# Hybrid encoder on eight cores: the carried state's decay factors raised in the first phase and loaded for each tile

## The chip, the cores and the metric

The kernel runs on all eight cores of one Trainium2 chip. Each core has one stream of 4096 new frames and four streams of 64 further frames, 4352 positions in all, and no core talks to another. The time of an execution is that of its slowest core, in microseconds of the device. A core has five queues of instructions that run side by side: TensorE (PE), VectorE (DVE), ScalarE (ACT), GpSimd (POOL) and SyncE (SP), which here only issues DMAs. Semaphores order them.

## What is computed

One layer: a norm, one input projection to 5648 columns, two token mixers side by side, one output projection, a residual add and a last norm. The change is in the second mixer, a state space recurrence of 16 heads, evaluated in chunks (the kernel takes chunks of 128 positions, one tile, where the reference has 64; the sum is the same). Cut to what matters:

```python
a_cum = jnp.cumsum(dt * a, axis=2)                  # within the chunk
l_dec = jnp.exp(where(causal, a_cum[l] - a_cum[s], -inf))
y_diag = einsum('bclsg,bclsge,bcsgep->bclgep', cb, l_dec, xdt)
states = einsum('bclgn,bclge,bclgep->bcgepn', bm, exp(a_cum[-1:] - a_cum), xdt)
def step(h, inp):                                   # from chunk to chunk
    s, d = inp
    return h * d[..., None, None] + s, h
y_off = einsum('bclgn,bcgepn,bclge->bclgep', cm, h_in, jnp.exp(a_cum))
y = y_diag + y_off
y = rms_norm((y + xs * d_skip) * silu(z), norm_w)
```

The factor `exp(a_cum)` in `y_off`, one number for each head and position, is "the decay factor of the carried state". It multiplies what the state from before the tile gives to the tile's outputs.

## The kernel before

**First phase** (0 to about 700 us of the trace). Nine blocks `m` of 512 positions (the last has 256), each in eight steps `h`. TensorE projects x, g and u (line 656) into four PSUM slots, a ring, and four times in a block the v columns of the next block (lines 627 and 628). ScalarE copies x out (lines 788 and 796), VectorE runs the convolution over it (line 969) and gates u (line 1002), and each frees a ring slot. At `h == 1` VectorE makes the sums over positions, at `h == 3` the TensorE turns the sums and their companions so that heads lie on partitions (`pe_agT`, `AG4` -> ring slot), and `dve_split(m)` (lines 889 to 896) writes them as pairs of bf16, high part and rest, into `Vag`. At `h == 6` ScalarE runs `act_cluster(m + 1)` (lines 747 to 763), all of the block's Exp and Ln in one go, between its Silu work. At `h == 7` SP runs `sp_ag(m)` (lines 1115 to 1125): for each pair of tiles one store of the rows to `agd` in DRAM and two to `rd`. Behind it in SP's order come the stores of the convolved x (line 1229) and, at `h == 0` of the next block, the load of `xT` with a transpose (line 1201), on which the v projection of that block waits.

**Second phase**, the scan (from about 713 us). 34 tiles of 128 positions, tile `t`. All orders are written out by hand, one loop for each queue. In `decay(t, g, b)` (line 1469) four matmuls of 512 columns make the exponents of the decay inside a tile, `lexp(t, g)` (line 1632) raises them. TensorE's order in iteration `t` (lines 1584 to 1611) is: `cb(t+1)`, `decay(t+1, 0)`, `inner(t, 0)`, `decay(t+1, 1)`, `out_a(t-1, 0)`, `decay(t+1, 2)`, `decay(t+1, 3)`, for 4 <= t < 32 two z blocks (`z_block`, line 1449: 16 matmuls of 512 columns, of 256 columns for t >= 28), `inner(t, 1)`, `expo(t+1)`, `out_a(t-1, 1)`, `gram(t-1)`, `state(t)`, `out_b(t-1)`. The decay matmuls use two PSUM halves in turn, so the third waits for the first `lexp`, the fourth for the second.

`expo(t)` (line 1479) is the part that the change removes: eight matmuls with the 0/1 matrix `sel` as weights and the rows `VA` as the moving operand. They spread each head's exponent, the sum of the bf16 pair, over that head's 64 partitions, in `P`, the two halves of PSUM `R0`. `eexp(t)` (line 1638) raises both halves to `Et[t % 2]` in f32, and `y_half` (line 1719) on VectorE multiplies with it (line 1725). `P` is also where the z blocks and `state` write.

ScalarE's order in iteration `t` (lines 1690 to 1716) is: four `lexp(t+1)`, for 4 <= t < 32 two Silu of the z blocks (line 1630), `eexp(t+1)`, `rstd2(t-1)` (Ln and Exp of one column, lines 1657 and 1658, behind a wait for `diag_ready`), `state_copy(t+1)` (line 1651), `final(t-2)` (lines 1663 to 1667). Loads of ScalarE's function tables are not written in the kernel; they are put in where the function needs one. VectorE's order in iteration `t` is: `cb_mask`, `y_half(t, 0)`, `add_a`, `m_half`, `y_half(t, 1)`, `m_half`, `add_a`, `diag(t-1)` (which ends with `diag_ready`, line 1764), `state_add(t)`, two `add_b(t-1)` (line 1756; they need `rstd2`'s result).

SP issues the loads of the scan in the order of lines 1861 to 1906: at the start weights `Wo` (4 MB), `aT`, `xT`, a row over all partitions (`nf_bc`, line 1877), `XR`, then in each iteration `sp_rows`, `sp_rfl` (the `rd` rows that `decay` needs, line 1189), `sp_half`, `sp_aT` and so on.

## Time and profile before

| | us |
|---|---|
| median of 3 runs (1272.77 to 1275.61) | 1275.02 |
| the profiled execution | 1276.3 |
| its span, slowest core (5) | 1275.2 |
| spans of the eight cores | 1263.3 to 1275.2 |
| TensorE busy | 1142.2 (90%) |
| VectorE busy | 874.4 (69%) |
| ScalarE busy | 730.8 (57%) |
| GpSimd busy | 440.9 (35%) |
| granted TensorE clock, all cores | 0.965 to 0.969 |
| HBM traffic of the core | 187.7 MB, 147 GB/s |

The page of the profile has the span in 40 slices, 32 us each. Each digit is a tenth of the slice; PEclk is the granted clock of TensorE.

```profile
PE   4857999699999999999969589999999999999865
DVE  2554887678788787868875468666777677667643
ACT  5244657347373736454635436777777777777532
PEclk9978999899999999999979789999999999999998
DMA  8999465744535361414472856565656575655332
```

Slices 22 and 23 are the passage from the first phase to the second. In rows of a timeline the columns are: start, length, engine, line of the kernel, operation, what it writes and reads, how often, and in brackets how long the engine was idle before it and what ended that. A busy engine is not by itself the one that sets the time; which wait ends last is read from the timelines.

### The profile page before, as it was taken

What the parts mean: (1) busy time and instruction counts of PE and PEld (TensorE: products, weight loads), DVE (VectorE), ACT (ScalarE), POOL (GpSimd) and SP (SyncE); (2) the same over time, 40 slices, a digit from 0 to 9 for tenths busy, and PEclk for the clock granted to TensorE, in tenths of its full rate; (3) what the DMA queues carried; (4) which work ended last, traced back from release to release, by engine and by line L of the source; (5) the groups of instructions that cost most, each with busy time, mean ns of one, the idle gap of its engine ahead of it and who ended that gap; (6) DMA issues with size and microseconds to landing.
All of it is one profiled execution on the core that took longest, in us unless ns stands there. A gap on an engine that the chain in (4) does not pass through costs nothing.

```text
span 1275.2 us, 23786 instructions; the slowest of 8 cores (1263.3 to 1275.2 us)
## 1 busy us (share of the span) xinstructions
PE 1142.2 (90%) x7112; PEld 588.0 (46%) x7112; DVE 874.4 (69%) x1359; ACT 730.8 (57%) x1280; POOL 440.9 (35%) x338
## 2 busy tenths in 40 slices
PE   4857999699999999999969589999999999999865
PEld 3433444244444444444446244555555555555543
DVE  2554887678788787868875468666777677667643
ACT  5244657347373736454635436777777777777532
POOL 4211313214232323224452214444444444445242
PEclk9978999899999999999979789999999999999998
DMA  8999465744535361414472856565656575655332
GB/s 238 165 168 181 122 170 134 145 148 129 162 103 160 101 189 62 145 58 124 126 178 74 256 136 171 144 182 141 185 142 176 153 180 153 157 155 171 104 116 83
DMA packets 211739, 187.70 MB, mean 147 GB/s; under 512 B 83129, under 2 KB 185101, under 8 KB 209502
## 3 DMA queue, kind: packets, MB, share of 16 engines
q1 hardware_dynamic: 195918, 174.64, 48.2%
q0 software_dynamic: 15696, 11.54, 7.8%
q8 instruction: 61, 1.00, 0.3%
q14 instruction: 64, 0.52, 0.2%
HBM read 112.44 MB, written 69.36 MB: 143 GB/s over the span
## 4 chain that ended last, share of the span: by engine, by line
PE 64%; DVE 12%; issue 8%; ACT 6%; DMA 5%; SPq 4%; POOL 1%; DVEq 0%; ACTq 0%; POOLq 0%
PE R L656 15%; PE MO L1554 9%; PE MO L1545 9%; DVE acc L969 7%; PE R L1454 7%; PE R L627 4%; PE R L628 4%; PE R L1475 3%; DMA XF<-xp 2%; PE R L1506 2%; PE R L1516 2%; PE R L1487 1%; PE R L1563 1%; PE R L1527 1%; PE R L1535 1%
## 5 line engine op out<-in xcount | busy, mean ns | idle before, releaser
L969 DVE SCALAR_TENSOR_TENSOR acc<-raw,cst,acc 128x512 f32<-128x512 bf16 (+1 forms) x324 | 280.1, 870 | 73.0 <-ACT raw L796 34.0
L656 PE MATMUL R<-xT,Wx 128*128 128x512 bf16 (+1 forms) x864 | 192.7, 371 | 10.5 <-ACT raw L796 8.7
L1101 POOL TENSOR_TENSOR aTr<-mx,ug 128x512 bf16<-128x512 f32 (+1 forms) x72 | 87.1, 1209 | 325.0 <-DVE mx L1009 324.9
L1853 POOL TENSOR_TENSOR XR<-XR,nf_bc 128x1024 f32<-128x1024 f32 x34 | 80.0, 2354 | 287.2 <-ACT XR L1667 287.2
L656 PE MATMUL R<-xT,Wg 128*128 128x512 bf16 (+1 forms) x576 | 132.0, 373 | 17.4 <-DVE ug L1002 12.4
L656 PE MATMUL R<-xT,Wu 128*128 128x512 bf16 (+1 forms) x576 | 131.0, 371 | 8.3 <-DVE ug L1002 8.3
L1545 PE MATMUL MO<-Wo,aT 128*128 128x512 bf16 x544 | 129.9, 382 | 0.0
L1554 PE MATMUL MO<-Wo,bT 128*128 128x512 bf16 x544 | 124.8, 383 | 0.6 <-DVE XR L1749 0.6
L656 PEld LDWEIGHTS R<-xT,Wx 128*128 128x128 bf16 x864 | 80.8, 98 | 95.0 <-issue 17.8
L788 ACT ACTIVATE acc<-R,cst 128x512 f32<-128x512 f32 (+1 forms) x108 | 81.5, 755 | 72.5 <-PE R L656 69.1
L769 ACT COPY VS<-R 128x1024 f32<-128x1024 f32 x34 | 34.3, 1014 | 147.0 <-PE R L628 147.0
L1725 DVE TENSOR_TENSOR ye<-R,Et 128x512 f32<-128x512 f32 x68 | 47.0, 691 | 101.2 <-PE R L1516 101.2
L627 PE MATMUL R<-Wv,xT 128*128 128x512 bf16 x272 | 104.3, 383 | 9.0 <-DMA xT<-hd 8.7
L628 PE MATMUL R<-Wv,xT 128*128 128x512 bf16 x272 | 104.6, 385 | 0.0
L1454 PE MATMUL R<-xT,Wv 128*128 128x512 bf16 (+1 forms) x480 | 101.6, 365 | 0.0
L656 PEld LDWEIGHTS R<-xT,Wg 128*128 128x128 bf16 x576 | 55.9, 100 | 79.8 <-issue 23.1
L1636 ACT ACTIVATE Mt<-R 128x512 bf16<-128x512 f32 x136 | 73.6, 590 | 28.3 <-PE R L1475 27.7
L656 PEld LDWEIGHTS R<-xT,Wu 128*128 128x128 bf16 x576 | 56.6, 99 | 71.7 <-issue 11.3
L1829 POOL TENSOR_TENSOR hTf<-hTf,cdp 128x1024 f32<-128x1024 f32 x32 | 73.0, 2280 | 28.0 <-ACT hTb L1651 27.6
L1554 PEld LDWEIGHTS MO<-Wo,bT 128*128 128x128 bf16 x544 | 53.2, 98 | 61.1 <-issue 3.8
L1743 DVE TENSOR_TENSOR Mt<-Mt,CBm 128x1024 bf16<-128x1024 bf16 x68 | 69.0, 1016 | 11.2 <-ACT Mt L1636 11.1
L1545 PEld LDWEIGHTS MO<-Wo,aT 128*128 128x128 bf16 x544 | 49.7, 98 | 56.3 <-issue 2.7
(247 smaller groups left out, 2003.3 us busy)
## 6 DMA issues: line engine op xcount, KB each, us to landing
XF<-xp SPq DMA_DIRECT2D x32, 512.0 KB, 5.1
XR<-xp SPq DMA_DIRECT2D x32, 512.0 KB, 4.1
yp<-XR SPq DMA_DIRECT2D x32, 512.0 KB, 2.7
actd<-actb SPq DMA_DIRECT2D x96, 128.0 KB, 1.9
aT<-atd SPq DMA_DIRECT2D x17, 512.0 KB, 4.6
xtd<-xT SPq DMA_DIRECT2D x8, 1024.0 KB, 6.8
atd<-aTr SPq DMA_DIRECT2D x64, 128.0 KB, 3.8
xT<-xtd SPq DMA_DIRECT2D x8, 1024.0 KB, 6.6
```

Of the source, the lines that this page charges most:

```text
L627: nc.tensor.matmul(P[:, 0:512], lhsT=lh, rhs=Wv[:, kk, 0:512], start=(kk == 0), stop=(kk == 7))
L628: ins = nc.tensor.matmul(P[:, 512:1024], lhsT=lh, rhs=Wv[:, kk, 512:1024], start=(kk == 0), stop=(kk == 7))
L656: ins = nc.tensor.matmul(P[:, 0:T], lhsT=W[:, kk, c * 128:(c + 1) * 128], rhs=X[:, kk, 0:T], start=(kk == 0), stop=(kk == 7))
L788: nc.scalar.activation(out=acc[:, p % 3, 0:T], in_=P, func=AF.Identity, scale=cwb[:, p, 3:4], bias=cwb[:, p, 4:5])
L969: ins = nc.vector.scalar_tensor_tensor(out=A, in0=src, scalar=cwb[:, p, k:k + 1], in1=A, op0=ALU.mult, op1=ALU.add)
L1101: aT_ready.inc(nc.gpsimd.tensor_tensor(out=aTr[h % 4][:, 0:T], in0=mx[:, h % 2, 0:T], in1=ug[h % 2][:, 0:T], op=ALU.mult))
L1454: ins = nc.tensor.matmul(B[b][:, 0:T], lhsT=Wz[:, k, zb * 128:(zb + 1) * 128], rhs=xT[xb][:, k, 0:T], start=(k == 0), stop=(k == 7))
L1545: ins = nc.tensor.matmul(O[c], lhsT=aT[f % 2][:, k, 128 * r:128 * r + 128], rhs=Wo[:, k, c * 512:(c + 1) * 512], start=(k == 0), stop=(k = ...
L1554: ins = nc.tensor.matmul(O[c], lhsT=bT[t % 2][:, k, :], rhs=Wo[:, 8 + k, c * 512:(c + 1) * 512], start=(k == 0), stop=(k == 7))
L1636: L_ready.inc(nc.scalar.activation(out=Mt[t % 2][:, 512 * g:512 * g + 512], in_=R1[:, b * 512:b * 512 + 512], func=AF.Exp))
L1829: hdec_ready.inc(nc.gpsimd.tensor_tensor(out=v3(hTf[hf_][:], 64), in0=v3(hTf[hf_][:], 64), in1=cd.unsqueeze(2).to_broadcast([128, 16, 64]) ...
L1853: fin_ready.inc(nc.gpsimd.tensor_tensor(out=XR[(t - 2) % 3][:], in0=XR[(t - 2) % 3][:], in1=nf_bc[:], op=ALU.mult))
```

## The change

In the first phase `dve_split` also copies the turned sums from PSUM to a new f32 buffer `Ef`. ScalarE raises the 16 rows of `a_cum` in it, for each pair of tiles, at the end of `act_cluster` (`act_erows`), and SP stores them to a new DRAM array `ed`, four small DMAs for each block behind those of `sp_ag` (two for the last block, which is raised and stored in the scan's first iterations). In the second phase `expo` and `eexp` are gone, with `sel`, `VA` and the load of `VA`'s rows. `sp_E(t)` loads `Et[t % 2]` instead: two DMAs, each 4 KB of DRAM read once for every one of 64 partitions, 512 KB for a tile. `y_half` waits for these. The first two tiles' loads stand ahead of the second half of `Wo` at the scan's start. The others are issued an iteration ahead, behind a wait for the VectorE operation that has last read the buffer. The diff, without declarations and the smaller edits of semaphore counts:

```diff
+            if M > 0:
+                act_erows(M - 1)
+        def act_erows(m):
+            act.wait_ge(ag_ready, m + 1)
+            for q in range(ntil(m) // 2):
+                ins = nc.scalar.activation(out=Ef[64 * q:64 * q + 16, :], in_=Ef[64 * q:64 * q + 16, :], func=AF.Exp)
+            Er_ready.inc(ins)
...
@@ dve_split
             dve.wait_ge(st_ag, ST_AG * m)
+            nc.vector.tensor_copy(out=Ef[0:w, :], in_=P)
...
@@ sp_ag
-                st_ag.inc(nc.sync.dma_start(out=agd[:, 512 * m + 256 * q:512 * m + 256 * q + 256], in_=V))
+                st_ag.inc(nc.sync.dma_start(out=agd[32:64, 512 * m + 256 * q:512 * m + 256 * q + 256], in_=V[32:64]))
...
+            if m < 8:
+                sp_erows(m)
+        def sp_erows(m):
+            sp.wait_ge(Er_ready, m + 1)
+            for q in range(ntil(m) // 2):
+                for a in range(2):
+                    st_ag.inc(nc.sync.dma_start(out=ed[4 * m + 2 * q:4 * m + 2 * q + 2, a].rearrange("i k t -> k i t"),
+                                                in_=v3(Ef[64 * q + a:64 * q + 16:2, :], 128)))
...
@@ sp_rows
-                sp.wait_ge(E_full, 2 * (2 * f - 2))
...
-            ld_rows[s].inc(nc.sync.dma_start(out=VA[s], in_=agd[0:32, tk]))
...
@@ pe_scan
-            def expo(t):
-                f, r = t // 2, t % 2
-                pe.wait_ge(ld_rows[f % 2], 32 * (f // 2 + 1))
-                pe.wait_ge(sel_set, 1)
-                for b in range(2):
-                    pe.wait_ge(*read_P[b])
-                    for q in range(4):
-                        k = 4 * b + q
-                        ins = nc.tensor.matmul(P[b][:, q * 128:(q + 1) * 128], lhsT=sel[:, k * 128:(k + 1) * 128],
-                                               rhs=VA[f % 2][:, 128 * r:128 * r + 128], start=True, stop=True)
-                    E_full.inc(ins)
-                    read_P[b] = (E_ready, 2 * t + b + 1)
...
-                if t + 1 < 34:
-                    expo(t + 1)
...
@@ act_scan
-            def eexp(t):
-                for b in range(2):
-                    act.wait_ge(E_full, 2 * t + b + 1)
-                    act.wait_ge(yoe_ready, max(0, 2 * (t - 1)))
-                    E_ready.inc(nc.scalar.activation(out=Et[t % 2][:, 512 * b:512 * b + 512], in_=R0[:, b * 512:b * 512 + 512], func=AF.Exp))
...
-            eexp(0)
+            act_erows(8)
             state_copy(0)
...
-                if t + 1 < 34:
-                    eexp(t + 1)
                 if 1 <= t < 35:
                     rstd2(t - 1)
...
@@ dve_scan
-                dve.wait_ge(E_ready, k + 1)
+                dve.wait_ge(ld_E[t % 2], 32 * (t // 2 + 1))
...
@@ sp_scan
+            def sp_E(t):
+                if t >= 2:
+                    sp.wait_ge(yoe_ready, 2 * (t - 1))
+                sp.wait_ge(st_ag, ST_AG * (t // 4 + 1) if t < 32 else ST_AG * 8 + 48 + 32)
+                for a in range(2):
+                    ld_E[t % 2].inc(nc.sync.dma_start(out=Et[t % 2][64 * a:64 * a + 64, :],
+                                                      in_=ed[t, a].rearrange("k t -> (k t)").partition_broadcast(64)))
             sp_wo(0)
             sp_wo(1)
             sp_aT(0)
+            sp_E(0)
+            sp_E(1)
             sp_wo(2)
...
+                if 1 <= t and t + 1 < 34:
+                    sp_E(t + 1)
+                if t == 2:
+                    sp_erows(8)
```

## Rows read from the trace of the kernel before

**Rows 1.** Stretch of the scan: us, busy of each engine (instructions), PEclk, DMA share, GB/s.

```profile
900.00:1000.00 100.00, 99.30 (x683) 50.79 (x683) 68.62 (x110) 74.36 (x124) 45.68 (x21) 1.00 0.60 167
```

**Rows 2.** Timeline of VectorE, tile to tile: start us, length us, engine, line, tiles, count.

```profile
937.34 0.69 DVE L1725 TENSOR_TENSOR ye<-R,Et 128x512 f32<-128x512 f32 x1 [2.98 <-PE R L1516]
...
941.20 0.28 DVE L1764 TENSOR_REDUCE sB<-dgj 128x1 f32<-128x128 f32 x1
...
952.45 0.69 DVE L1725 TENSOR_TENSOR ye<-R,Et 128x512 f32<-128x512 f32 x1 [2.97 <-PE R L1516]
```

**Rows 3.** Timeline of ScalarE, the same tile.

```profile
934.62 1.28 ACT L1630 ACT_TABLE_LOAD   x1 [0.91 <-PE R L1454]
...
937.62 1.28 ACT L1642 ACT_TABLE_LOAD   x1 [0.62 <-PE R L1487]
...
941.58 0.30 ACT L1657 ACTIVATE sB<-sB,cst 128x1 f32<-128x1 f32 x1 [1.57 <-DVE sB L1764]
...
942.23 1.22 ACT L1651 CAST hTb<-hTf 128x512 bf16<-128x512 f32 x2
...
946.33 1.07 ACT L1636 ACTIVATE Mt<-R 128x512 bf16<-128x512 f32 x2
```

**Rows 4.** Timeline of all engines, PEld weight loads too: before the fourth decay matmul.

```profile
947.51 0.10 PEld L1475 LDWEIGHTS R<-XF 128*128 128x128 bf16 x1 [0.36 <-issue]
```

**Rows 5.** Timeline of TensorE, the same tile: `expo` and what follows.

```profile
937.10 0.61 PE L1487 MATMUL R<-VS,sel 32*128 32x128 bf16 x8
937.64 1.90 PE L1545 MATMUL MO<-Wo,aT 128*128 128x512 bf16 x8
```

**Rows 6.** Groups by line, ScalarE: table loads, count, total us, mean ns, idle before.

```profile
L1630 ACT ACT_TABLE_LOAD x28 | 35.9, 1283 | 23.1 <-PE R L1454 22.9
```

**Rows 7.** Timeline of VectorE at half-length z blocks: from one tile to the next.

```profile
1148.26 0.69 DVE L1725 TENSOR_TENSOR ye<-R,Et 128x512 f32<-128x512 f32 x1 [1.28 <-PE R L1516]
...
1161.89 0.69 DVE L1725 TENSOR_TENSOR ye<-R,Et 128x512 f32<-128x512 f32 x1 [1.43 <-PE R L1516]
```

**Rows 8.** Timeline of ScalarE around a half-length z block.

```profile
1145.24 1.09 ACT L1636 ACTIVATE Mt<-R 128x512 bf16<-128x512 f32 x2 [0.33 <-PE R L1475]
1146.45 1.28 ACT L1630 ACT_TABLE_LOAD   x1
1147.75 0.66 ACT L1630 ACTIVATE xh<-R 128x256 bf16<-128x256 f32 x2
```

**Rows 9.** Timelines at a block boundary of the first phase: ScalarE, VectorE, TensorE.

```profile
366.18 0.76 ACT L788 ACTIVATE acc<-R,cst 128x512 f32<-128x512 f32 x1
...
367.53 7.30 DVE L969 SCALAR_TENSOR_TENSOR acc<-raw,cst,acc 128x512 f32<-128x512 bf16 x6 [1.53 <-ACT raw L796]
...
375.58 1.89 PE L656 MATMUL R<-xT,Wu 128*128 128x512 bf16 x8 [1.11 <-DVE ug L1002]
```

**Rows 10.** Timeline of SP's queue there: two row stores of the first phase.

```profile
374.41 1.03 SPq L1125 DMA_DIRECT2D rd<-VagA  x2
```

**Rows 11.** Waits of TensorE from 200 to 270 us.

```profile
PE R L627 <- DMA xT<-hd: 8.7, 1, 8.7
```

**Rows 12.** Timeline of ScalarE at the last block boundary.

```profile
645.95 0.63 ACT L804 ACTIVATE actb<-acc 128x512 bf16<-128x512 f32 x1 [3.52 <-DMA actd<-actb]
```

**Rows 13.** Waits of TensorE from 700 us on: total us, times, longest.

```profile
PE R L1475 <- DMA XF<-rd: 12.1, 1, 12.1
```

**Rows 14.** Stretch of that start in which TensorE waits (columns as in rows 1).

```profile
725.00:738.00 13.00, 0.96 (x4) 0.36 (x3) 2.86 (x6) 1.24 (x3) 3.76 (x2) 0.50 1.03 319
```

**Rows 15.** Two DMAs of the scan's start, each by its own line, with its landing.

```profile
L1146 SPq DMA_DIRECT2D xT<-xtd x1: 2177/2177/2177, 718.1 to 718.1; - x1
...
DMA to landing us min/median/max: 14.6/14.6/14.6
...
L1877 SPq DMA_DIRECT2D nf_bc<-norm_f_w x1: 1321/1321/1321, 720.3 to 720.3; - x1
...
DMA to landing us min/median/max: 14.7/14.7/14.7
```

## What the change will do to the time: the prediction

> **What bounds the kernel now.** I read the slices first, then TensorE's waits, then the timelines of one tile, and last the passage between the phases. The execution had 1276.3 us, its span 1275.2, so 1.1 lie outside; it stands 1.3 over the median of 1275.0. In the scan TensorE is busy 99.3 of 100 us at full clock [rows 1], and at first sight nothing but TensorE's work counts. One tile shows that this is only half of it. VectorE's first operation of the second `y_half` starts at 937.34, and 15.11 us later the same one for the next tile, at 952.45 [rows 2]. Follow what happens between. VectorE works without a pause to the end of `diag` at 941.48 (941.20 + 0.28) [rows 2]. ScalarE has waited 1.57 us for just that and starts the Ln of `rstd2` at 941.58; from there it has no pause either through `state_copy` and `final`, and starts the next two `lexp` at 946.33; they end at 947.40 [rows 3]. The fourth decay matmul needs the second of these: its weight load starts at 947.51, after 0.36 us in which TensorE loaded nothing [rows 4]. Then come z blocks and `inner`, whose end starts the next `y_half`. So a loop closes through VectorE, ScalarE and TensorE, every link released by the one before, 10.17 us from 937.34 to 947.51 and 4.94 from there to 952.45. It has the same length as the tile. **TensorE's own work and this loop are tied**; TensorE looks full because both take 15.1 us. `expo` and `eexp` lie outside the loop: `expo` starts after `inner`'s end, which is what the loop goes through, and `eexp` runs in ScalarE's time ahead of the 1.57 us of waiting.
>
> **What is taken away.** `expo` takes TensorE 0.54 us (937.10 to 937.64) for each of 34 tiles [rows 5], 18.4 us in all, if TensorE alone bound. Since the loop doesn't contain it, I take no gain from it where z blocks run. Around them (tiles 1 to 3, and at the states' turning after tile 31) there is some, bounded by 0 and 7 x 0.54 = 3.8; I take 1.5. `eexp` frees ScalarE of two operations, in time in which it waits anyhow: 0.
>
> **What is moved: a table load.** In each iteration with z blocks ScalarE switches to the Silu table and back, 28 times each; a load is 1.283 us [rows 6]. In the trace a load starts only when the wait of the operation that it serves is over, not before: the one for Silu after the wait for line 1454, the one for Exp after 0.62 us of waiting for `expo` [rows 3]. The load back stands at `eexp` now, the first Exp after Silu, outside the loop. With `eexp` gone the first function after Silu is the Ln of `rstd2`, behind the wait for `diag_ready`. So the load comes to stand between 941.58 and the Ln, **inside the loop**. The path from there is `rstd2`, `state_copy`, `final`, `lexp`, the third and fourth decay matmul, and behind them wait the z blocks and `inner`. One thing gives a little back: `state_copy` starts at 942.23 [rows 3], and what it waits for from `state_add`, behind `diag` on VectorE, is no longer late then; I allow 0.1. The price is 1.20 a tile, with bounds 1.0 and 1.4. The loads of iterations 4 to 30 delay the z blocks of iterations 5 to 31, 27 of them; that of iteration 31 delays only `add_b`, which nothing waits for soon. In 23 of them the z blocks have 512 columns: 23 x 1.20 = 27.6. In the last four they have 256 columns and the tile takes 13.63 us (1148.26 to 1161.89) [rows 7], where the loop, shorter by 16 x 256 columns at 2.4 GHz, 1.71, has 13.40; with 1.20 more it is 14.60, so 0.97 each, 3.9. Sum **+31.5**. For TensorE it will look like a wait ahead of the third decay matmul: 0.54 less work and 1.2 more length give 1.7 us idle in a tile of 16.3.
>
> The Trainium skill ("ScalarE: Activation LUTs", section "What happens when an `exp` ACTIVATE runs") says that the compiler places the load right before the ACTIVATE that needs it; by that rule the load can't slip ahead of the wait, and the trace agrees.
>
> **What the first phase gets.** (a) ScalarE raises two pieces of 16 x 256 at the end of `act_cluster`. Nearest row: two Silu of 128 x 256 together take 0.66 us [rows 8]; I take 0.6. Line 788 starts at 366.18 right behind the cluster; VectorE's convolution has then waited 1.53 us for ScalarE and goes on without a pause, and TensorE waits 1.11 us for VectorE's gating at 375.58 [rows 9]. So ScalarE's 0.6 goes straight to TensorE: at six block boundaries, 3.6. (b) SP gets four more stores in front of line 1229 and of the load of `xT`. Two stores of `rd` take 1.03 us of its queue [rows 10], so four take 2.0. At most boundaries the load of `xT` lands with more than that in hand. After block 1 it is late already, 8.7 us [rows 11], and there 2.0 is paid in full (in place of the 0.6). At the last boundary ScalarE waits 3.52 us for a store of SP's [rows 12], and TensorE through it: 2.0 there, and 0.6 of (a). (c) VectorE's copy to `Ef` at `h == 3` lies ahead of v matmuls that use no ring slot: 0. Sum of the phase 3.6 + 2.0 + 2.6 = **+8.2**, with bounds 0 (all in waits) and 13 (2.0 at every second boundary too).
>
> **The scan's start.** TensorE waits 12.1 us for the `rd` rows of tile 2 [rows 13], which land behind all that SP has issued before them, the DMA engines full at 319 GB/s and the clock at half (0.50) [rows 14]. `sp_E(0)` and `sp_E(1)` put 1 MB more in front. By the rate it is 1.05 MB / 319 GB/s = 3.3 us; by the landings of two DMAs one after the other (735.0 less 732.7) 512 KB of the same form, a row over all partitions, take 2.3 us [rows 15], so 4.6 for both. The second is the nearer kind: **+4.4**, bounds 2 and 8. `y_half(0, 0)` also waits for `sp_E(0)`, some 5 us longer than now, but all that hangs on it is done before the `rd` rows land; were it not, it would be a few us more, within the bound. Later `sp_E(t)`: its wait for `yoe_ready` is over when SP arrives (that `y_half` lies two iterations before the one that needs the data), so nothing is held back behind it, and its data has a whole tile to land, 512 KB or 2.3 us of a DMA time that is 60% taken [rows 1]: 0.
>
> **Sum:** 1276.3 + 31.5 + 8.2 + 4.4 - 1.5 = 1318.9, less 1.3 for the median: **1317.6**. With the bounds: 27 x (1.0 to 1.4) is 27 to 38, the first phase 0 to 13, the start 2 to 8, the gain 0 to 3.8, so 1300 to 1334.
>
> **Rivals.** (A) *TensorE's work is the only bound.* For it: 99.3% busy, and no wait of TensorE on ScalarE named in these stretches. Against: the loop adds up to the tile. Were the loop 1.8 us shorter than the tile (1.2 for the load, 0.54 for the shorter tile), `expo` would be gained in full: 1276.3 - 18.4 + 12.6 - 1.3 = 1269, faster than now; that slack is the point from which it decides, and I find under 0.1. Chance 6%. (B) *The load moves but is hidden, or loop and work are tied and neither changes*, for example a load that starts ahead of its wait: then only first phase and start are left, 1276.3 + 12.6 - 1.5 - 1.3 = 1286. Chance 10%. (C) *The clock.* 1.7 us idle in each tile may cost TensorE its full clock, which fell to 0.50 in the long wait of the start [rows 14]. Against: in the page's slices it shows under 9 only where TensorE's busy digit is 8 or less, and two of the three slices with an 8 keep a 9; a tile of 14.6 busy in 16.3 would be such an 8. If one tile in ten ran at half clock, 2.7 x 14.6 = 39 more: 1357. Chance 5%. (D) *A switch of tables costs more than its load.* In the rows the Exp before the load ends at 1146.33, the load starts at 1146.45 and the Silu behind it at 1147.75, 1.42 in all [rows 8]. That leaves 0.14 beside the load. Were as much again as a load paid at each of 27, once it stands in the loop, it were 35 more: 1352. Chance 3%. The same page of the Trainium skill ("What ACT_TABLE_LOAD costs") gives a drain of 1.38 us beside the load's 1.283; an estimate by it has 27 x 1.38 = 37 more, and the trace agrees with the load and shows no drain.
>
> **Chances.** The forecast's case has 76%, in 1300 to 1334; A 6%, B 10%, C 5%, D 3%. The forecast's case is nearly all of the 8 in 10, so the range is its own with 2 us more below and 1 above for the edges of B and C: 1298 to 1335. A measurement of this kernel can tell about 0.2% (2.5 us) from no change. Faster by more: A, 0.05. Within it: an edge of A and B, 0.03. Slower: 0.92.
>
> **What the profile will show.** Right: 28 table loads at line 1657 and none at 1642, each after ScalarE's wait for line 1764; tiles of about 16.3 us between the first `ye` of one and of the next; TensorE waiting ahead of line 1475 for line 1636 by 1 to 2 us a tile, at full clock; TensorE's wait for the `rd` rows ending 4 to 5 us later than 738, plus the first phase's delay; the ScalarE cluster 0.6 longer and the wait at line 656 with it. Wrong: tiles of 14.6 us (A), loads at 1657 that start before 1764 has ended or tiles of 15.1 (B), PEclk under 1 in the scan (C), a gap between load and Ln (D). `ye` waiting for a DMA after tile 1 would be a cost that I have at nothing.

## The result, and the profile after it

The changed kernel takes **1317.12 us** (median of four, 1314.68 to 1318.24) where the kernel before takes 1273.99: a ratio of 1.0335, with a 95% interval of 1.0314 to 1.0356. That is slower by 3.4%. The forecast was 1317.6, in a range of 1298 to 1335. The profiled execution has a span of 1315.8 us on its slowest core, 40.6 more than the one before. That the median came out within 0.5 us of the forecast is in part luck: it is a sum of terms that missed in both directions, so the terms have to be read one by one. Every time below is the median of a kernel's fast runs, as in some runs the cores of one die or of both show a lower granted clock and the run takes longer.

The line numbers of the kernel have moved: `rstd2`'s Ln is now line 1653, the Silu of the z blocks 1632, `lexp` 1638, `diag`'s end 1758, `cb_mask` 1731, `y_half`'s first operation 1719, the decay matmul 1493.

The scan first, as in [rows 1]: the same columns, one stretch of the changed kernel.

```profile
900.00:1000.00 100.00, 89.17 (x600) 44.83 (x598) 70.36 (x106) 62.61 (x110) 39.15 (x18) 1.00 0.74 183
```

TensorE has 10 us in 100 without work where it had 0.7, at full granted clock. The timelines of VectorE over one tile [rows 2], and of ScalarE in it [rows 3], now read:

```profile
959.25 0.69 DVE L1719 TENSOR_TENSOR ye<-R,Et 128x512 f32<-128x512 f32 x1 [2.91 <-PE R L1521]
...
963.11 0.28 DVE L1758 TENSOR_REDUCE sB<-dgj 128x1 f32<-128x128 f32 x1
...
965.53 1.41 DVE L1750 SCALAR_TENSOR_TENSOR XR<-MO,sB,XR 128x512 f32<-128x512 f32 x2 [0.94 <-ACT sB L1654]
966.86 0.41 DVE L1731 CAST CBm<-R 128x256 bf16<-128x256 f32 x1
...
975.35 0.69 DVE L1719 TENSOR_TENSOR ye<-R,Et 128x512 f32<-128x512 f32 x1 [2.90 <-PE R L1521]
```

```profile
963.48 1.28 ACT L1653 ACT_TABLE_LOAD   x1 [4.49 <-DVE sB L1758]
964.77 0.29 ACT L1653 ACTIVATE sB<-sB,cst 128x1 f32<-128x1 f32 x1
...
965.29 1.14 ACT L1647 CAST hTb<-hTf 128x512 bf16<-128x512 f32 x2
...
969.31 1.06 ACT L1638 ACTIVATE Mt<-R 128x512 bf16<-128x512 f32 x2
```

ScalarE is idle for 4.49 us and only then, with `diag` done at 963.39, starts the load. The tile has 16.10 us (959.25 to 975.35) where it had 15.11. The price is 0.99, and it can be read from the two timelines: the load adds 1.28; `state_copy`, which no longer comes too early for VectorE's `state_add`, gives back 0.21 between the Ln and `lexp` (Ln to `lexp` was 4.75, 941.58 to 946.33, and is 4.54, 964.77 to 969.31); and from `lexp` to the next `ye` it is 6.04 instead of 6.12.

The page's group for the loads, the counterpart of [rows 6]; there is none at the `lexp`, and the only other loads of the scan's tiles are the 28 at Silu's line 1632:

```profile
L1653 ACT ACT_TABLE_LOAD x28 | 35.9, 1283 | 125.7 <-DVE sB L1758 125.7
```

TensorE's waits over the whole program (us in total, times, longest):

```profile
PE R L1493 <- DVE CBm L1731: 26.7, 28, 1.3
PE R L1493 <- ACT Mt L1638: 20.6, 32, 3.7
...
PE R L629 <- DMA xT<-hd: 12.1, 5, 9.5
PE R L1493 <- DMA XF<-rd: 11.6, 1, 11.6
PE R L658 <- ACT raw L807: 11.5, 10, 2.6
PE R L1505 <- DVE bT L1726: 8.0, 3, 6.8
```

The first line is one that the forecast did not have: most of TensorE's waiting in a tile is not for ScalarE's `lexp` but for VectorE's `cb_mask`. The wait for `xT` answers to [rows 11], that for the `rd` rows to [rows 13]. Those for `xT` and for ScalarE's copies (`raw`) have become more in number, five and ten; before they were one and four.

The first phase, at the boundary that follows the one of [rows 9] and [rows 10]: ScalarE, then SP's queue.

```profile
440.22 0.82 ACT L773 ACTIVATE Ef<-Ef 16x256 f32<-16x256 f32 x2
441.07 0.78 ACT L799 ACTIVATE acc<-R,cst 128x512 f32<-128x512 f32 x1
```

```profile
449.94 2.75 SPq L1146 DMA_DIRECT2D ed<-Ef  x4
...
454.12 4.33 SPq L1221 DMA_TRANSPOSE xT<-hd  x1
```

As a mark for how far the phase has come ("the mark" from here on) I take the first matmul of `pe_actot` in the last block, in the timeline of TensorE. The kernel before has it at 642.08, the changed one at 651.49:

```profile
642.08 0.31 PE L728 MATMUL R<-dA,triS 128*128 128x32 f32 x2
```

```profile
651.49 0.31 PE L730 MATMUL R<-dA,triS 128*128 128x32 f32 x2
```

From these marks and from VectorE's `ye` operations the 40.6 us of the two spans divide as follows (the mark; the first `ye` of tile 1 at 740.35 and 753.42; that of tile 4 at 777.51 and 789.65, of 28 at 1142.89 and 1176.98, of 31 at 1183.77 and 1221.42, the end at 1275.2 and 1315.8):

| stretch | predicted | measured |
|---|---|---|
| first phase, to the mark | 8.2 | 9.4 |
| mark to tile 1 | 4.4 | 3.7 |
| tiles 1 to 3 | -1.5 | -0.9 |
| tiles 4 to 27 | 27.6 | 22.0 |
| tiles 28 to 30 | 3.9 (with tile 31) | 3.6 |
| tile 31 to the end | 0 | 2.9 |

The two columns of traces are of two different cores, each the slowest of its execution (5 before, 7 in the changed kernel), so it matters how far cores of one execution lie apart. In tiles 4 to 27 they agree: 365.0 to 365.4 before, 387.3 to 387.7 in the changed kernel. At the mark they don't: 632.4 to 642.1 before and 642.1 to 651.5 in the changed kernel, 10.4 apart in the mean of the eight. From tile 31 to the end it is 91.0 to 93.8 before and 91.3 to 94.4 in the changed kernel, so most of the 2.9 is the choice of the core.

### The profile page after: what moved, and what is told of

The parts are those of the page before. It is cut to its first block, busy times and chain, and to the rows that moved or that the text cites. A ratio compares the mean times of both kernels' runs of the same rounds, so it can differ in the third digit from the quotient of the medians.

```text
span 1315.8 us, 23118 instructions; the slowest of 8 cores (1300.7 to 1315.8 us)
## 1 busy us (share of the span) xinstructions
PE 1130.6 (86%) x6840; PEld 571.7 (43%) x6840; DVE 896.9 (68%) x1367; ACT 696.0 (53%) x1229; POOL 435.8 (33%) x338
## 4 chain that ended last, share of the span: by engine, by line
PE 48%; ACT 15%; DVE 14%; issue 11%; DMA 6%; SPq 5%; ACTq 1%; DVEq 0%; POOL 0%; POOLq 0%
PE R L658 17%; PE R L1472 7%; DVE acc L981 5%; PE MO L1550 4%; PE R L629 4%; PE R L630 4%; ACT L1653 3%; ACT junkB L1659 2%; DMA xT<-hd 2%; PE R L1493 2%; PE MO L1559 2%; DVE Mt L1737 2%; DVE XR L1743 1%; ACT hTb L1647 1%; DMA XF<-xp 1%
## 5 line engine op out<-in xcount | busy, mean ns | idle before, releaser
L981 DVE SCALAR_TENSOR_TENSOR acc<-raw,cst,acc 128x512 f32<-128x512 bf16 (+1 forms) x324 | 276.8, 859 | 78.1 <-ACT raw L807 41.1
L658 PE MATMUL R<-xT,Wx 128*128 128x512 bf16 (+1 forms) x864 | 193.8, 372 | 12.8 <-ACT raw L807 11.5
L1113 POOL TENSOR_TENSOR aTr<-mx,ug 128x512 bf16<-128x512 f32 (+1 forms) x72 | 84.1, 1168 | 340.7 <-DVE mx L1021 340.6
L1559 PE MATMUL MO<-Wo,bT 128*128 128x512 bf16 x544 | 127.5, 388 | 2.0 <-DVE XR L1743 2.0
L629 PE MATMUL R<-Wv,xT 128*128 128x512 bf16 x272 | 104.3, 383 | 12.6 <-DMA xT<-hd 12.1
L1737 DVE TENSOR_TENSOR Mt<-Mt,CBm 128x1024 bf16<-128x1024 bf16 x68 | 89.7, 1320 | 13.6 <-ACT Mt L1638 11.8
```

Source lines behind the costliest of these rows:

```text
L629: nc.tensor.matmul(P[:, 0:512], lhsT=lh, rhs=Wv[:, kk, 0:512], start=(kk == 0), stop=(kk == 7))
L658: ins = nc.tensor.matmul(P[:, 0:T], lhsT=W[:, kk, c * 128:(c + 1) * 128], rhs=X[:, kk, 0:T], start=(kk == 0), stop=(kk == 7))
L981: ins = nc.vector.scalar_tensor_tensor(out=A, in0=src, scalar=cwb[:, p, k:k + 1], in1=A, op0=ALU.mult, op1=ALU.add)
L1113: aT_ready.inc(nc.gpsimd.tensor_tensor(out=aTr[h % 4][:, 0:T], in0=mx[:, h % 2, 0:T], in1=ug[h % 2][:, 0:T], op=ALU.mult))
L1559: ins = nc.tensor.matmul(O[c], lhsT=bT[t % 2][:, k, :], rhs=Wo[:, 8 + k, c * 512:(c + 1) * 512], start=(k == 0), stop=(k == 7))
L1737: M_ready.inc(nc.vector.tensor_tensor(out=M3, in0=M3, in1=CBm[t % 2][:, g:g + 1, :].to_broadcast([128, 8, 128]), op=ALU.mult))
```

## The experiments

All kernels were run beside the kernel before on the same chip; ratios are to that. The theory that they test: the load in the loop costs 1 us a tile and can be taken out of it; the first phase and the start cost the rest; and the gain that the change has to offer, TensorE's time for `expo`, is not cashed because a loop through ScalarE holds the tile. The rivals are in the expectations, which stand in front of each result as quotations.

### The load, taken out of the loop

```diff
                     silu_z(t // 4 + 1, 2 * (t % 4), R0)
                     silu_z(t // 4 + 1, 2 * (t % 4) + 1, R0)
+                    nc.scalar.activation(out=sB[:, 8:9], in_=epsc, func=AF.Exp)
```

> The changed kernel with one more ScalarE operation: an Exp of one column right behind the two Silu of the z blocks, so that the table is loaded back there and not behind the wait for diag. If the load inside the loop is what costs the scan its time, the tile goes from 16.10 us back to 15.1, 27 x 0.99 = 27 us less, so about 1290 us; the loads at rstd2's Ln are gone from the trace. If the time comes from the 512 KB loads of Et or from VectorE, nothing changes (1317).

Measured: **1290.82** (ratio 1.0133, 1.0109 to 1.0157). ScalarE's timeline has the load ahead of the wait, and the wait in front of a bare Ln:

```profile
937.06 1.28 ACT L1695 ACT_TABLE_LOAD   x1
938.35 0.20 ACT L1695 ACTIVATE sB<-cst 128x1 f32<-128x1 f32 x1
941.55 0.29 ACT L1653 ACTIVATE sB<-sB,cst 128x1 f32<-128x1 f32 x1 [2.99 <-DVE sB L1759]
```

The tiles are 15.04 and 15.09 (`ye` at 907.18, 922.22, 937.31), the loads still 28 and 28. One operation of one column, 0.20 us long, in time in which ScalarE is idle, is worth 26.3 us, 0.94 for each of 28 iterations. So the load costs what it costs by its place, not by its length.

### The matmuls taken away, nothing put in their place

The kernel before without `expo` and `eexp`; `Et` is set to ones once, so that the decay factors are left out.

```diff
-            eexp(0)
...
-                if t + 1 < 34:
-                    eexp(t + 1)
...
-                if t + 1 < 34:
-                    expo(t + 1)
...
-                dve.wait_ge(E_ready, k + 1)
+                dve.wait_ge(dve_own, et_set[0])
```

> The kernel before with the scan's eight matmuls (expo) and the two Exp that follow (eexp) left out, and nothing put in their place: y_half multiplies with a constant of ones (so the decay factor of the carried state is left out of the result). No load of Et, nothing new in the first phase or in SP's queue. Theory of the moved table load: tiles of 16.1 us, 27 x 0.99 = 27 us slower than before minus 1 to 2 us gained where no z blocks run, about 1300 us, though only work was taken away. Rival (TensorE's work is the bound): 18 us faster than before, 1256. Rival (DMA contention makes the scan slower): not slower than before.

Measured: **1298.76** (1.0194, 1.0168 to 1.022). Less work and nothing else, and the kernel is 1.9% slower. The tile is 16.10 (929.64 to 945.74), TensorE's waits are those of the changed kernel, with no load of `Et` in the program at all:

```profile
PE R L1474 <- DVE CBm L1732: 26.4, 28, 1.0
PE R L1474 <- ACT Mt L1632: 20.6, 32, 3.7
```

The same with the early Exp:

> As the run before, with the one-column Exp behind the Silu pair (the decay factor is again a constant of ones). What is then left against the kernel before is the removal of expo and eexp alone. If the loop through VectorE and ScalarE is tied with TensorE's work, tiles stay at 15.1 and the time is that of before less 1 to 3 us, 1271 to 1274. If TensorE's 0.54 us a tile count, it is 1256.

Measured: **1267.87** (0.9968, 0.9935 to 1.0001), 3 us under the expectation; tiles of 15.02 to 15.10 for the most part. This is the whole effect of taking `expo` and `eexp` out when the load keeps its place: hardly to be told from none. TensorE is then busy for 96.02 of 100 us and waits some 0.3 us a tile for `lexp`. And it puts a number on the loads of `Et` in the steady state: undisturbed tiles have 15.04 with them (the first experiment), and 15.02 and 15.04 without (928.95, 943.97, 959.01). So they don't lengthen such a tile. But they are not free. In the kernel with the early Exp the slowest core waits for late loads of `XR` in `add_a` (VectorE, stretch from 760 to 1230 us):

```profile
DVE XR L1744 <- DMA XR<-xp: 13.1, 8, 7.9
```

The longest of these waits is in a tile of 20.1 us. Tiles 4 to 27 take 366.8 us on this core and 363.0 to 363.8 on the seven others, where the kernel without loads has 362.1 to 362.4 on all eight. Summed over the eight cores of one execution, VectorE waits 54.5 us for `XR` in this stretch, and 4.4 us in the kernel that differs in its scan only by having no loads of `Et`. In the kernel before it is 0.2, in the changed kernel with its tiles of 16.1 it is 8.8. So with tiles this short the loads of `Et` make those of `XR` late. Whether it is by the bytes or by the places in SP's queue is open.

### The first phase's part

The changed kernel without `act_erows`, the copy to `Ef` and the stores to `ed`; the loads of `Et` read rows of `xp` instead, so that their traffic stays.

> The changed kernel without what it adds to the first phase: no copy to Ef, no Exp of it, no stores to ed; the scan's two DMAs a tile load rows of xp of the same size instead (so the factors of the carried state are not the right numbers). The first phase added 9.4 us by the marks of its blocks; if that all comes from these three, the time is 1317 - 9 = 1308 and the marks stand as before. If part comes from the larger program or the queue's other edits, less than 9 is gained.

Measured: **1305.64** (1.0237, 1.0209 to 1.0265), so the first phase's part is 11.5 us by the medians. By the marks it is 9.4 against the kernel before on the two slowest cores. The mark stands at 638.92 here, and in the mean of the eight cores at 635.6, where it is 637.0 before and 647.4 in the changed kernel; TensorE waits for `xT` once and for ScalarE's copies four times, as in the kernel before. Then the same work, but elsewhere:

```diff
             lnd_ready.inc(nc.scalar.activation(out=lnd[:, 0:w], in_=dtc[:, 0:w], func=AF.Ln))
-            if M > 0:
-                act_erows(M - 1)
...
                         conv_in(h, 1)
+                        if h == 6 and m < 8:
+                            act_erows(m)
                         conv_out(12 * m + p1 - 1)
...
-            if m < 8:
-                sp_erows(m)
...
+                    if h == 1 and m > 0:
+                        sp_erows(m - 1)
                     if h == 1:
```

> The changed kernel with the whole computation, and with the two steps of the first phase moved to where less waits behind them: ScalarE raises the rows of block m behind the convolution's copy of the second piece of h == 6 instead of at the end of act_cluster (the table is the same there, so no switch is added), and SP stores them one block later, in front of zeros(m + 1), instead of ahead of the load of xT. Theory (what the first phase got longer by are ScalarE's 0.87 us ahead of the convolution and SP's 2.75 us ahead of xT): of the 9.4 us of the first phase 6 to 9 are gained, as the 0.8 us of ScalarE stay ahead of the next Silu: 1309 to 1311. Rival (ScalarE and SP have no slack in the first phase, and it matters not where the work stands): 1317.

Measured: **1309.81** (1.027, 1.0246 to 1.0294). ScalarE's and SP's timelines:

```profile
434.47 0.26 ACT L765 ACTIVATE lnd<-dtc 128x64 f32<-128x64 f32 x1 [0.43 <-DVE dtc L941]
434.64 0.76 ACT L797 ACTIVATE acc<-R,cst 128x512 f32<-128x512 f32 x1
435.30 0.57 ACT L805 CAST raw<-R 128x512 bf16<-128x512 f32 x1
435.76 0.83 ACT L771 ACTIVATE Ef<-Ef 16x256 f32<-16x256 f32 x2
```

```profile
445.43 5.75 SPq L1219 DMA_TRANSPOSE xT<-hd  x1
...
453.38 3.08 SPq L1144 DMA_DIRECT2D ed<-Ef  x4
```

The mark is at 644.71, 6.8 earlier than in the changed kernel (8.6 in the mean of the eight cores), and the median falls by 7.3, as expected. Up to the seventh block's mark the phase takes as long as in the kernel before (517.33, before 517.22); the 2.5 us that are left stand in the last two blocks. So it was the place: up to there the same 0.83 us of ScalarE and the four stores cost nothing. How the first phase's cost divides between ScalarE's part and SP's is not shown, as both were removed, and both were moved, together.

### The scan's start

The changed kernel without `sp_E(0)` and `sp_E(1)`.

> The changed kernel without the two loads sp_E(0) and sp_E(1) at the head of SP's queue for the scan: Et is set to ones on VectorE at the scan's start, so the decay factors of tiles 0 and 1 are left out, and the loads of the tiles from 2 on stand as they were. Theory (the start is SP's queue: two loads of 512 KB stand ahead of the rd rows of tile 2, for which TensorE waits): the rd rows are there 3.7 to 4.4 us sooner than in the changed kernel, counted from the scan's first matmul, and VectorE's wait of 7 us ahead of the first ye is gone: 1317.1 - 3.7 = 1313.4. Rival (another thing binds the start, and the two loads are hidden): 1317.

Measured: **1313.68** (1.0303, 1.0287 to 1.0319), 3.4 less. From the mark to the landing of the `rd` rows it is 95.0 us (652.61 to 747.64), 99.6 in the changed kernel (651.49 to 751.12) and 96.0 in the one before (642.08 to 738.06). The wait for the rows is not shorter (13.0 us, 11.6 in the changed kernel), as TensorE arrives there earlier too: VectorE's 7.2 us of waiting for the first `Et` and TensorE's 6.8 behind it are gone, and they had been hidden in front of the rows. To see whether the queue or the bytes bind, I changed the order alone, in the kernel before:

```diff
             sp_aT(0)
+            sp_rfl(2)
             sp_wo(2)
...
-                if t + 2 < 34:
+                if 1 <= t and t + 2 < 34:
                     sp_rfl(t + 2)
```

> The kernel before with the same change of order at the scan's start: sp_rfl(2) behind sp_aT(0) and ahead of sp_wo(2), nothing else. It shows how much of the last step is independent of the change that this study is about. Theory: the wait of 12.1 us for the rd rows falls by 4 to 8 us, 1274.1 - 5 = 1269. Rival: the wait moves to Wo, 1273 to 1274.

Measured: **1266.82** (0.9935, 0.9921 to 0.995), 7.7 less than 1274.47 beside it. The wait of 12.1 us in [rows 13] is gone from TensorE's list of waits. The rows are 128 KB that stood behind 4 MB (half of `Wo`, `xT`, `nf_bc`, `XR`), so their place in the queue costs most of what can be had here. Not all of the wait is gained: in the mean of the eight cores it is 10.5 us less from the mark to tile 1, but 4.5 more in tiles 1 to 3, where what was put behind the rows comes later (`add_a` waits 4.3 us for `XR` on the slowest core).

### The second line of waits, through VectorE

The forecast put all of TensorE's waiting ahead of the third decay matmul. The trace has 0.97 us ahead of the second, for `cb_mask`, which stands behind `add_b` and its wait for ScalarE (965.53 and 966.86 above). Is that a price of its own? `cb_mask` was moved ahead of `add_b`:

```diff
-                if t + 1 < 34:
+                if t + 1 < 34 and (t == 0 or t + 1 >= 32):
                     cb_mask(t + 1)
...
+                if t + 2 < 32:
+                    cb_mask(t + 2)
                 if t >= 1:
                     add_b(t - 1, 0)
```

> The changed kernel with VectorE's cb_mask of the next tile moved ahead of add_b (for tiles 2 to 31), nothing else. In the changed kernel add_b waits 0.94 us for ScalarE's rstd2, cb_mask stands behind it, and TensorE's second decay matmul waits 0.97 us for cb_mask, 28 times; the third then waits 0.5 us for lexp. Theory (the tile's length is set by the way through ScalarE to lexp, and the wait for cb_mask is only time that TensorE would lose a little later anyway): the wait for CBm goes (26.7 to under 3 us in all), that for Mt grows by as much (20.6 to about 45), tiles stay at 16.1 and the time at 1317. Rival (VectorE's way is a bound of its own, and each wait is paid by itself): tiles of 15.1, 26 us less: 1291.

Measured: **1315.26** (1.0331, 1.0306 to 1.0356), which can't be told from the changed kernel's 1317.12 (1.0335); tiles of 16.11 (915.05 to 931.16). The wait for `CBm` is down to one of 1.0 us, and the other one has taken all of it over, 20.6 + 26.7 = 47.3:

```profile
PE R L1493 <- ACT Mt L1638: 47.2, 32, 3.7
```

The wait for `cb_mask` was in front of the same matmuls that `lexp` holds up anyway. The largest line in the list of waits was worth nothing, the second one set the tile.

### What the change has to give

With the early Exp ScalarE still waits 2.99 us for `diag`, and `final(t - 2)`, 3.1 us of work that waits for nothing recent, stands behind it, in the loop. Moved ahead of it, with the early Exp:

```diff
+                if 2 <= t < 32:
+                    final(t - 2)
                 if 1 <= t < 35:
                     rstd2(t - 1)
                 if t + 1 < 32:
                     state_copy(t + 1)
...
-                if 2 <= t < 32:
-                    final(t - 2)
```

> The changed kernel with the early Exp behind the Silu pair as in the first experiment, and final(t - 2) put ahead of rstd2(t - 1) instead of behind state_copy. ScalarE waits 3.0 us there for diag with the early Exp alone, and final is 3.1 us of work that waits for nothing recent, so the loop through VectorE, ScalarE and TensorE gets 2.5 to 3 us shorter. Theory (what holds the tile at 15.03 with the early Exp is that loop, and TensorE's own work without expo is 14.5): tiles of 14.5 to 14.6, TensorE busy over 99 of 100 us, 27 x 0.45 = 12 us less than 1290.8: 1279. Rival (another loop, for example VectorE's, holds 15.03): 1290.

Measured: **1263.21** (0.9915, 0.9886 to 0.9944), 16 us better than expected. The sizes that I had missed: TensorE's own work is less than 14.5 (below), and tiles 1 to 3 and 28 to 30 gain 2.9 and 3.6 us too (36.54 to 33.66, 41.40 to 37.77). Timeline of ScalarE, from the early Exp on:

```profile
911.30 0.20 ACT L1695 ACTIVATE sB<-cst 128x1 f32<-128x1 f32 x1
911.41 1.04 ACT L1659 ACTIVATE junkB<-XR 128x1024 bf16<-128x1024 f32 x1
...
914.51 0.29 ACT L1653 ACTIVATE sB<-sB,cst 128x1 f32<-128x1 f32 x1
...
916.63 0.60 ACT L1638 ACTIVATE Mt<-R 128x512 bf16<-128x512 f32 x1 [0.26 <-PE R L1493]
917.96 0.60 ACT L1638 ACTIVATE Mt<-R 128x512 bf16<-128x512 f32 x1 [0.73 <-PE R L1493]
```

The Ln has no wait left, and the `lexp` wait for TensorE: the loop no longer holds the tile. The stretch and TensorE's timeline, behind the last matmul of `inner`:

```profile
900.00:1000.00 100.00, 98.95 (x672) 50.83 (x671) 69.93 (x119) 73.24 (x127) 42.59 (x21) 1.00 0.86 212
```

```profile
938.42 0.40 PE L1521 MATMUL R<-VS,hTb 128*128 128x128 bf16 x4
938.65 1.89 PE L1550 MATMUL MO<-Wo,aT 128*128 128x512 bf16 x8
```

From tile 4 to tile 28 it takes 343.80 us (before 365.38), and single tiles have 14.28 and 14.29 (932.00, 946.28, 960.57). I had taken `expo` at 0.54 a tile [rows 5], start to start. But without it the next matmul starts 0.23 behind the start of the last four of `inner`, while with it those four start at 936.77 and the same matmul at 937.64, 0.87 later. So `expo` costs 0.64 at its place, and TensorE's own work with it is, as an estimate, 14.29 + 0.64 = 14.93. That leaves 0.18 in the 15.11 of the kernel before for which the loop answers. And in the kernel before, the same move alone:

> The kernel before with final(t - 2) put ahead of rstd2(t - 1), nothing else. Theory (in the kernel before TensorE's work with expo and the loop are both 15.1 us): the loop gets shorter by 1.5 to 3 us, TensorE's work stays, so tiles of 15.05 to 15.1 and 1272 to 1274. Rival (the loop alone held the tile, and TensorE's work is under 15): 1262 to 1268.

Measured: **1271.93** (0.9991, 0.9978 to 1.0004). No gain that can be told from none, as expected, but not for the expected reason alone: the mean tile is 15.26 (366.18 us for 24), and TensorE waits 27 times for `cb_mask` now.

```profile
PE R L1475 <- DVE CBm L1737: 8.8, 27, 0.6
```

ScalarE has `eexp` (1.09) still in front of `final` there, so `rstd2` starts late, `add_b` waits 0.93 for it, and `cb_mask` behind. Here the wait for `cb_mask` seems to count, as three of the four `lexp` of a tile wait for TensorE: 15.26 less 0.33 (8.8 / 27) is 14.93, again the estimate of TensorE's own work. That taking `eexp` out of ScalarE, which by itself brings nothing, is what makes room for `final` is an argument from this timeline; no run has it alone.

### All together

The changed kernel with early Exp, `final` ahead, and the first phase's steps moved:

> The changed kernel with the whole computation and three of the moves put together: the early Exp behind the Silu pair, final(t - 2) ahead of rstd2(t - 1), and the two steps of the first phase moved behind the convolution's copy and one block later (as in the runs of the same names). Theory (the first phase's part and the scan's part are independent): the 6.8 us that the first phase gained by itself come off the 1263.2 of the run with early Exp and final: 1256, tiles of 14.3. Rival (the later stores of the rows hold up the first loads of the scan, or the first phase's gain turns into a longer wait for the rd rows of tile 2): 1263.

Measured: **1254.26** (0.9843, 0.9822 to 0.9865), 8.9 less than 1263.21, where 6.8 was expected; the four runs lie between 1250.3 and 1259.2, so the two can't be told apart. Tiles 4 to 27 have 343.8 us again. The late loads of `XR` are here too: in tiles 28 to 30 the slowest core takes 41.4 us, others 37.7. And with the order of the start changed:

> The kernel of the run before this one, and SP's order at the scan's start changed: sp_rfl(2) stands behind sp_E(0) and ahead of sp_wo(2), sp_wo(3), sp_E(1), sp_xT(2), nf_bc and sp_xr(0), instead of behind all of them. Theory (TensorE's wait of 11 to 13 us for the rd rows of tile 2 is the queue ahead of them): that wait falls to under 4 us; TensorE then comes 4 to 8 us earlier to what needs the second half of w_out, so 3 to 7 us are gained: 1251. Rival (the start is bound by the bytes, about 8 MB at 320 to 400 GB/s, and the wait only moves to Wo or x): no more than 1 us.

Measured: **1251.67** (0.982, 0.9807 to 0.9833), 2.6 less than the run before it, where 3 to 7 were expected; the two intervals overlap, so a gain is not shown by the times. By the traces the wait for the `rd` rows is gone, and from the mark to tile 4 it is 4.7 us less in the mean of the eight cores. On the slowest core 5.7 us are lost again to late loads of `XR` (VectorE waits 28.0 us for them, tiles 4 to 30 take 387.2 instead of 381.5). At the start VectorE now waits for the first `Et`, and TensorE waits 10.0 us behind that:

```profile
727.14 0.69 DVE L1720 TENSOR_TENSOR ye<-R,Et 128x512 f32<-128x512 f32 x1 [10.41 <-DMA Et<-ed]
```

This version computes everything and is 22.8 us under the kernel before (1274.47 beside it). Of these, 7.7 are to be had without the change (1266.82), and moving `final` alone brings nothing there, so the change, rightly embedded, is worth about 15, in place of the 43 that it costs as it stands. What `final` and the start's order bring together without the change was not run.

## Why the prediction was right, and where not

**The bound.** Right: the loop through `diag`, `rstd2`, `state_copy`, `final`, `lexp` held the tile together with TensorE's work. Without `expo` and with the load in its place the loop alone holds 15.04; with `final` moved too, the work alone holds 14.29. "Tied" was true to 0.2 only: the loop 15.1, TensorE's work, by the estimate above, 14.93. The sentence of the Trainium skill that the prediction draws on for the load's place stands in "ScalarE: Activation LUTs", section "Step-by-step: what each stage is for".

**The load in the loop.** The mechanism is shown by the first two experiments: it starts behind the wait of the operation that it serves, as in [rows 3], and 26 us go with its place. The term was mis-sized: 1.20 a tile predicted, 0.99 measured. The step that failed is "`state_copy` ... I allow 0.1": it gave 0.21, and another 0.08 came behind `lexp`. Over tiles 4 to 27 it is 22.0 instead of 27.6; of the difference 0.5 is the first of these tiles, which took 16.6 before and takes 16.1 now.

**TensorE's wait.** "A TensorE wait ahead of the third decay matmul" of 1.7 us: wrong in place. 0.97 stands ahead of the second, for `cb_mask`, 0.5 ahead of the third. I had followed the wait of `add_b` for `rstd2` nowhere, though the order of VectorE has `cb_mask` behind it. It changed nothing in the time, as the experiment with `cb_mask` shows.

**First phase.** Predicted 8.2, measured 9.4 by the marks of the slowest cores, 10.4 by the mean mark of all eight and 11.5 by the medians. ScalarE's two pieces take 0.82 and not 0.6: my row was of Silu on 128 x 256 from PSUM, and the piece of 16 partitions is no cheaper (405 ns each in the page's groups). SP's four stores take 2.75 and not 2.0. The distribution was off as well: from one block's mark to the next it is 0.8 to 1.2 at most boundaries, 1.6 from the third to the fourth and 2.3 from there to the fifth, and 1.1 at the last, where I had 2.6. The Trainium skill ("ScalarE: Activation LUTs", section "What ACT_TABLE_LOAD costs") has 186 ns + 0.833 ns for each column for an operation with immediate scale and bias, measured on tiles of 128 partitions; an estimate by it is 399 ns for 256 columns. The trace agrees with 405, on 16 partitions.

**The start.** 4.4 predicted, 3.7 in the traces, 3.4 by the experiment: two loads of 512 KB took less of the queue than the 2.3 us each of [rows 15]. `y_half(0, 0)` waited 7.2 us for its load instead of "some 5", hidden as said: when the `rd` rows landed, TensorE had been waiting 11.6 us for them.

**The end.** At nothing in the forecast, 2.9 measured between the two slowest cores. Most of it is not the change's. In either kernel the cores lie between 91.0 and 94.4 us there, most of them near 91.3 or near 94: the changed kernel's core 1 has 91.3, core 0 of the kernel before 93.8, and the kernel without `expo`, whose tiles are those of the changed kernel, 91.8 on its slowest. The means of the eight are 92.3 before and 93.1 in the changed kernel. In the two profiled cores it goes with the mean granted clock (two stretches of some 58 and 34 us, in which TensorE is busy for three quarters and less of the time): 0.91 and 0.86 in the changed kernel, 0.97 and 0.91 before, means of stretches at 1.2 and at 2.4 GHz. Why some cores have the lower clock there is open.

**The rivals.** A (TensorE alone bounds, 1269) is refuted by tiles of 16.1. B (the load hidden) is refuted by its 28 waits of 4.5 us in front, and its number, 1286, is near that of the kernel with the early Exp, 1290.8, where the load is hidden. C (the clock): 1.00 in the scan, with TensorE at 89 of 100. D (a switch costs more than its load): the load ends at 964.76 and the Ln starts at 964.77. The drain of 1.38 us that the Trainium skill has beside the load ("ScalarE: Activation LUTs", section "What ACT_TABLE_LOAD costs") is not in this trace, nor in the time: moving the load out of the loop gave back 0.94 us a tile, not the 0.99 and 1.38 more that a drain beside it would have given.

**`Et` after tile 1.** The forecast had these loads at nothing. That holds for the time of the changed kernel: no `ye` of its slowest core waits for `Et` after the first, and tiles 4 to 27 are as long with the loads as in the kernel without `expo` (387.3 and 387.4). It no longer holds once the tile is shorter, by way of `XR`, as shown above.

**The sum.** Too much by 5.6 in tiles 4 to 27, 0.7 at the start and 0.3 in tiles 28 to 30, too little by 1.2 in the first phase, 0.6 in tiles 1 to 3 and 2.9 at the end. The last of these is mostly the core that was compared, and it cancels half of the error in the table load's price. So the load's mechanism was right, while the closeness of the total is in part luck.

## What to carry to other kernels

Before taking an operation out of ScalarE, ask which table load it was the first user of, and behind which wait the next user stands: the load moves there. An operation of one column ahead of the wait puts it back into idle time, for 0.2 us. And an engine that is 99% busy is not proof that its work is the bound; add up the loop that returns to it, and when loop and work are tied, shortening one of them gains next to nothing: here taking out `expo` with the load kept in its place gave 0.3%, moving `final` alone 0.1%, and both together 21.6 us in tiles 4 to 27. A long list of waits says where an engine stands, not what it would gain: of two waits in a row, the earlier can be free. And the slowest core sets the time: a load that costs nothing in an undisturbed tile can still make another load late on one core of eight.

## What was not expected of the hardware

- Two Exp of 16 x 256, SBUF to SBUF, take 0.82 us together, more than two Silu of 128 x 256 from PSUM (0.66, [rows 8]): an eighth of the partitions saved nothing.
- Eight matmuls of 128 columns cost their place 0.64 us where they are 0.54 long from start to start; the 0.1 more is in the handover behind `inner`, which is shorter when they are gone.
- Two loads of 256 KB a tile, one row spread over 64 partitions each, raise the DMA engines' share from 0.60 to 0.74 and land in 5.8 us (median). An undisturbed tile of 15.04 or of 14.29 us doesn't get longer by them, but in those kernels VectorE waits 54 to 84 us in all, over eight cores, for other loads that come late; without the loads of `Et` it is 4.4 us at most.
- In one execution the eight cores are within 0.4 us of each other over 24 tiles of the scan (365.0 to 365.4), and 9.7 us apart at the last block of the first phase (632.4 to 642.1).
